# An encoder block's kernel: the first block's experts chosen in four parts, and late projection pieces between its first batches

**Profiler page.** The page is one execution under the profiler, slowest core; times in us unless marked ns, Lnnn a source line. Parts: engine busy times, 40 slices in busy tenths (PEclk is TensorE's granted clock), DMA queues, the critical chain, the costliest instruction groups (busy, mean ns, idle before and its releaser), DMA issues.

```text
span 1788.2 us, 15589 instructions
## 1 busy us (share of the span) xinstructions
PE 1355.9 (76%) x4828; PEld 795.7 (44%) x4828; DVE 1319.7 (74%) x3007; ACT 389.0 (22%) x897; POOL 591.9 (33%) x518
## 2 busy tenths in 40 slices
PE   8998857988998776498788675888677776655554
PEld 7865653865664652144376232344464321111111
DVE  2514279778777388968767897889668979888887
ACT  0133121113432121355111222544101220000000
POOL 0000023324333133343343443435324446544440
PEclk9999988989999888698899987899889888777777
DMA  7544349989899977899999999999999999999995
GB/s 275 235 141 163 117 187 423 421 348 394 346 373 406 386 308 294 360 406 378 419 418 419 420 418 420 393 398 402 416 417 421 422 421 422 421 422 422 421 421 235
DMA packets 98979, 649.65 MB, mean 363 GB/s; under 512 B 10448, under 2 KB 11984, under 8 KB 23248
## 3 DMA queue, kind: packets, MB, share of 16 engines
q0 software_dynamic: 73728, 536.90, 73.3%
q1 hardware_dynamic: 25168, 111.76, 15.9%
HBM read 646.52 MB, written 2.10 MB: 363 GB/s over the span
## 4 chain that ended last, share of the span: by engine, by line
PE 39%; DVE 29%; DMA 24%; issue 4%; ACT 3%; POOL 1%; DVEq 0%; SPq 0%; POOLq 0%; ACTq 0%
DMA ring<-in_uv,idx 13%; PE psum L1409 11%; DVE ring L951 11%; PE psum L1219 9%; DMA proj<-in_w_chunks 6%; PE psum L1370 5%; PE psum L1204 4%; DVE y_dve L973 3%; DMA proj<-in_uv,idx 3%; DMA wbuf<-in_w_chunks 2%; PE psum L1275 2%; DVE proj L951 2%; PE psum L1337 2%; PE psum L1349 1%; PE psum L1304 1%
## 5 line engine op out<-in xcount | busy, mean ns | idle before, releaser
L640 POOL DMA_INDIRECT ring<-in_uv,idx x439 | 504.4, 1149 | 1051.8 <-PE psum L1409 676.7
L1409 PE MATMUL psum<-ring,proj 128*128 128x512 f32 x1108 | 595.6, 685 | 245.2 <-DVE proj L968 132.4
L951 DVE CUSTOM_DVE_ANT_0 ring<-ring,h 128x1024 f32<-128x1024 f32 x439 | 521.8, 1222 | 70.1 <-DMA ring<-in_uv,idx 66.3
L1409 PEld LDWEIGHTS psum<-ring,proj 128*128 128x128 f32 x1108 | 227.1, 215 | 575.8 <-issue 239.1
L1136 ACT ACTIVATE gelu<-dots 128x2 f32<-128x2 f32 x256 | 51.4, 203 | 824.2 <-DVE dots L951 823.8
L973 DVE SCALAR_TENSOR_TENSOR y_dve<-ring,wts,y_dve 128x1024 f32<-128x1024 f32 x162 | 207.4, 1280 | 2.0
L1409 PE MATMUL psum<-proj 128*128 128x512 f32 x172 | 102.4, 727 | 58.7 <-DVE proj L968 48.2
L1219 PE MATMUL psum<-wbuf,proj 128*128 128x256 f32 x576 | 131.3, 383 | 0.0
L640 POOL DMA_INDIRECT proj<-in_uv,idx x73 | 87.1, 1193 | 108.4 <-PE psum L1409 88.1
L1219 PEld LDWEIGHTS psum<-wbuf,proj 128*128 128x128 f32 x576 | 108.9, 192 | 20.7 <-issue 5.6
L773 DVE TENSOR_REDUCE negmax<-psum 128x1 f32<-128x512 f32 x64 | 42.7, 688 | 90.3 <-PE psum L1275 89.9
(11 more groups left out here) (175 smaller groups left out, 1398.7 us busy)
## 6 DMA issues: line engine op xcount, KB each, us to landing
wbuf<-in_w_chunks SPq DMA_DIRECT2D x28, 1024.0 KB, 20.1
proj<-in_w_chunks SPq DMA_DIRECT2D x26, 1024.0 KB, 18.6
ring<-in_w_in SPq DMA_DIRECT2D x17, 1024.0 KB, 9.9
wbuf<-in_w_in SPq DMA_DIRECT2D x12, 1024.0 KB, 9.1
ring<-in_w_chunks SPq DMA_DIRECT2D x10, 1024.0 KB, 5.0
ring<-in_uv,idx POOLq DMA_INDIRECT x439, 14.5
work<-in_w_chunks SPq DMA_DIRECT2D x16, 256.0 KB, 16.1
ring<-in_xT SPq DMA_DIRECT2D x4, 512.0 KB, 6.8
```

The source lines that it names most:

```text
L640: nc.gpsimd.indirect_dma_start(out=slot(n), out_offset=None, in_=uv_d, in_offset=bass.IndirectOffsetOnAxis(ap=idx[c % 2][:, i:i + 1], axis ...
L951: ins = v.tensor_tensor_reduce(out=u, in0=u, in1=h[B // BATCHES % 2][:], scale=1.0, scalar=0.0, op0=ALU.mult, op1=ALU.add, accum_out=dots[ ...
L1409: ins = t_.matmul(bank[j][:], diag_of(n), slot(n)[:, D + j * 512:D + (j + 1) * 512], start=False, stop=False, skip_group_check=True)
```

**Timings so far.**

| what | value |
|---|---|
| median of 3 runs | 1787.2 us (1785.9 to 1792.01) |
| profiled execution: its own time, its span | 1790.02 us, 1788.2 us |
| busy: PE, DVE, ACT, POOL | 76%, 74%, 22%, 33% |
| DMA over the span | 649.65 MB, mean 363 GB/s |
| gathers (queue q0) | 536.90 MB, 73.3% of 16 engines' span |
| all other loads (queue q1) | 111.76 MB, 15.9% |
| chain that ended last, by engine | PE 39%, DVE 29%, DMA 24%, issue 4%, ACT 3% |

**Computes.**

```python
proj = x @ w_in
qa, ka, va, qb, kb, vb, gate_logits = jnp.split(proj, [...], axis=-1)
ya = gqa_attention(qa, ka, va)
yb = diff_attention(qb, kb, vb, lam, subln_b, lambda_init)
gates = jax.nn.sigmoid(gate_logits + b_gate).reshape(B, S, 2, D)
merged = gates[:, :, 0, :] * (ya @ w_proj_a) + gates[:, :, 1, :] * (yb @ w_proj_b)
h = layer_norm(DN_ALPHA * x + merged @ w_out, ln1_g, ln1_b)
# the experts
q = (hf @ w_query).reshape(T, PEER_HEADS, 2, PEER_HALF)
s = jnp.einsum('thid,hind->thin', q, sub_keys).astype(jnp.float32)
sv, si = lax.top_k(s, PEER_TOPK)
cand = (sv[:, :, 0, :, None] + sv[:, :, 1, None, :]).reshape(T, PEER_HEADS, PEER_TOPK * PEER_TOPK)
cv, ci = lax.top_k(cand, PEER_TOPK)
i1 = jnp.take_along_axis(si[:, :, 0, :], ci // PEER_TOPK, axis=-1)
i2 = jnp.take_along_axis(si[:, :, 1, :], ci % PEER_TOPK, axis=-1)
experts = i1 * PEER_N_KEYS + i2
gates = jax.nn.softmax(cv, axis=-1)
u = jnp.take(u_table, eb, axis=0)
a = jnp.einsum('td,thkd->thk', hb, u).astype(jnp.float32)
w = jax.nn.gelu(a, approximate=False) * gb
vv = jnp.take(v_table, eb, axis=0)
y = jnp.einsum('thk,thkd->td', w.astype(hb.dtype), vv)
out = layer_norm(DN_ALPHA * h + y, ln2_g, ln2_b)
```

**Change tried.** The first block chooses its experts in four parts of two heads (the other blocks still in two of four), and the second part's choice is made before the third quarter of the key scores is sorted. GpSimd no longer waits for all eight query pieces, but, for each of the first ten slots, for the weight piece that lies in that buffer. Two of the eight late pieces go in six tiles between the first block's batches, so that the loop has six pieces and four batches fewer, and two more places of ORDER hold batches in block 1. Late pieces 2 to 4 have buffers of their own and load once the keys are transposed. In attention ScalarE, not VectorE, copies the outputs out of PSUM. The one-hot table of the choice is bf16, not float32.

```diff
-DVE_STEPS = 210
+DVE_STEPS = 202
+FIRST_DVE_STEPS = 246
...
-USED = "-xxxxxxxxxxx--x-x--xx-x-x-x-x-x-"
+USED = "-xxxxxxxxxxx--x-xxxxx-x-x-x-x-x-"
...
-                  "ln1_rows", "ln1", "h_tiles", "h_copy", "query0", "qq_copy0", "keys0", "query1", "s_copy0", "qq_copy1", "keys1",
-                  "query2", "s_copy1", "top0", "qq_copy2", "keys2", "query3", "top1", "cand0", "best0", "s_copy2",
-                  "qq_copy3", "keys3", "s_copy3", "begin", "chooseA0", "exp0", "chooseB0", "chooseC0", "top2", "E",
-                  "top3", "cand1", "E", "best1", "E", "chooseA1", "exp1", "chooseB1", "E", "chooseC1"])
+                  "ln1_rows", "ln1", "h_tiles", "h_copy", "query0", "qq_copy0", "keys0", "query1", "s_copy0", "top0",
+                  "qq_copy1", "keys1", "cand0", "best0", "query2", "s_copy1", "chooseA0", "exp0", "chooseB0",
+                  "chooseC0", "qq_copy2", "keys2", "top1", "cand1", "best1", "query3", "s_copy2", "qq_copy3", "keys3",
+                  "s_copy3", "chooseA1", "exp1", "chooseB1", "chooseC1", "begin", "early_tile0", "E", "early_copy0",
+                  "top2", "early_tile1", "E", "early_copy1", "early_tile2", "cand2", "best2", "early_copy2",
+                  "early_tile3", "chooseA2", "exp2", "E", "early_copy3", "chooseB2", "early_tile4", "chooseC2",
+                  "early_copy4", "top3", "E", "early_tile5", "cand3", "best3", "early_copy5", "chooseA3", "exp3",
+                  "chooseB3", "chooseC3"])
 EARLY = 2 * FIRST_ORDER.count("E")
 
-LATE_PIECES = 8
+
+
+EARLY_PIECES, LATE_PIECES = 2, 8
+DONE = EARLY + 2 * (LATE_PIECES - EARLY_PIECES)
...
+        def late_home(p):
+
+            if 2 <= p <= 4:
+                c = (p - 1) * COLS + QA + D
+                return proj[:, c:c + 2048]
+            return wbuf[:, p % 2, :]
...
+        def heads_of(b, n):
+            return (2 * n, 2) if b == 0 else (4 * n, 4)
+
+        def parts(b):
+            return 4 if b == 0 else 2
+
+        def all_parts(b):
+            return sum(parts(c) for c in range(b))
+
+        def cand_of(h0, nh):
+            at = (2 + h0 // 4) * 1024 + h0 % 4 * 256
+            return work[:, at:at + nh * CANDS].rearrange("p (h n) -> p h n", h=nh)
+
+
+        def eq_of(h0, nh):
+            at = h0 // 4 * 1024 + h0 % 4 * 256
+            return work[:, at:at + nh * 128].bitcast(BF16).rearrange("p (k a) -> p k a", a=TOPK)
+
+        def small(h0, nh, i):
+            at = (2 + h0 // 4) * 1024 + h0 % 4 * 256 + i * nh * TOPK
+            return work[:, at:at + nh * TOPK]
...
+            def load_late(p):
+                sp.dma_start(late_home(p), win_d[(KV_CH + p) * P:(KV_CH + p + 1) * P, :]).then_inc(late_landed[p], 16)
...
+            sp.wait_ge(kT_ready, 5)
+            for p in (2, 3, 4):
+                load_late(p)
...
-            for j in range(2):
-
-                sp.wait_ge(query_ready, 5 + j)
-                sp.dma_start(wbuf[:, j, :], win_d[(KV_CH + j) * P:(KV_CH + j + 1) * P, :]).then_inc(late_landed[j], 16)
-            for p in range(2, QG_CH):
-                sp.wait_ge(late_tiles_ready, (p - 1) * LATE)
-                sp.dma_start(wbuf[:, p % 2, :], win_d[(p + KV_CH) * P:(p + KV_CH + 1) * P, :]
-                             ).then_inc(late_landed[p % 2], 16)
+            for p, used in ((0, 5), (1, 6)):
+                sp.wait_ge(query_ready, used)
+                load_late(p)
...
-            pool.wait_ge(query_ready, 8)
-
             for c in range(NB):
-                for half in range(2):
-                    pool.wait_ge(chosen, 2 * c + half + 1)
+                for part in range(parts(c)):
+                    h0, nh = heads_of(c, part)
+                    pool.wait_ge(chosen, all_parts(c) + part + 1)
                     pool.sem_inc(waits_passed, 1)
-                    for i in range(half * SLOTS // 2, (half + 1) * SLOTS // 2):
+                    for i in range(h0 * TOPK, (h0 + nh) * TOPK):
                         n = c * SLOTS + i
                         if n in joins:
                             pool.wait_ge(merged_ready, 2 * joins[n] + 2)
...
                         elif n >= RING:
                             pool.wait_ge(slot_free[slot_no[n]], use_no[n])
                             pool.sem_inc(waits_passed, 1)
+                        elif ("slot", slot_no[n]) in FIRST_HOME:
+
+                            m = max(m for m in range(N_W) if FIRST_HOME[m] == ("slot", slot_no[n]))
+                            if m >= QUERY_W:
+                                pool.wait_ge(query_ready, m - QUERY_W + 1)
+                            else:
+                                pool.wait_ge(outproj_ready, 4)
...
-                    steps.alone(v.reciprocal(rs_inv[:, u:u + 1], rsum[:, u:u + 1]))
-                    dve.wait_ge(o_ready, b * UNITS + u + 1)
-                    v.tensor_scalar(yab[:, u * HD:(u + 1) * HD], o_bank(b, u)[:, 0:HD],
-                                    rs_inv[:, u:u + 1], None, ALU.mult).then_inc(o_taken, 1)
-                elif AH <= u < UNITS:
-                    dve.wait_ge(o_ready, b * UNITS + u + 1)
-                    c0 = AH * HD + (u - AH) * 2 * HD
-                    v.tensor_copy(yab[:, c0:c0 + 2 * HD], o_bank(b, u)[:, 0:2 * HD]).then_inc(o_taken, 1)
+                    v.reciprocal(rs_inv[:, u:u + 1], rsum[:, u:u + 1]).then_inc(rsum_inverted, 1)
...
-                steps.alone(v.tensor_tensor(eq[n], pf.unsqueeze(2).to_broadcast([P, half, TOPK]),
-                                            iota16[:].unsqueeze(1).to_broadcast([P, half, TOPK]), ALU.is_equal))
-                eq4 = eq[n].rearrange("p (h k) a -> p h k a", h=4)
-                steps.alone(v.tensor_tensor(eq4, eq4, sif[:, :, i, :].unsqueeze(2).to_broadcast([P, 4, TOPK, TOPK]),
+                steps.alone(v.tensor_tensor(eq, pf.unsqueeze(2).to_broadcast([P, size, TOPK]),
+                                            iota16[:].unsqueeze(1).to_broadcast([P, size, TOPK]), ALU.is_equal))
+                eq4 = eq.rearrange("p (h k) a -> p h k a", h=nh)
+                steps.alone(v.tensor_tensor(eq4, eq4, sif[:, :, i, :].unsqueeze(2).to_broadcast([P, nh, TOPK, TOPK]),
                                             ALU.mult))
-                steps.alone(v.tensor_reduce(e, eq[n], AX.X, ALU.add))
+                steps.alone(v.tensor_reduce(e, eq, AX.X, ALU.add))
...
+                u = step - 3
+                if 0 <= u < AH:
+                    act.wait_ge(rsum_inverted, b * AH + u + 1)
+                    act.wait_ge(o_ready, b * UNITS + u + 1)
+                    a.activation(yab[:, u * HD:(u + 1) * HD], o_bank(b, u)[:, 0:HD], ACT.Copy,
+                                 scale=rs_inv[:, u:u + 1]).then_inc(o_taken, 1)
+                elif AH <= u < UNITS:
+                    act.wait_ge(o_ready, b * UNITS + u + 1)
+                    c0 = AH * HD + (u - AH) * 2 * HD
+                    a.activation(yab[:, c0:c0 + 2 * HD], o_bank(b, u)[:, 0:2 * HD], ACT.Copy).then_inc(o_taken, 1)
...
+            def late_tile(p, tb):
+                pe.wait_ge(late_landed[p], 16)
+                pe.wait_ge(late_tiles_copied, p * LATE + tb)
+                tile_of(bank[1 + 3 * (p % 2) + tb][:, 0:CW], xT_late[:, tb - 1], late_piece(p), KV_CH + p
+                        ).then_inc(late_tiles_ready, 1)
...
+                elif name.startswith("early_tile"):
+                    n = int(name[10:])
+                    if n == 0:
+                        pe.wait_ge(s_ready, 4)
+                        pe.wait_ge(qqT_ready, 4)
+                        pe.wait_ge(xT_late_landed, 16)
+                    late_tile(n // LATE, n % LATE + 1)
...
-            pe.wait_ge(s_ready, 4)
-            pe.wait_ge(xT_late_landed, 16)
-            for p in range(LATE_PIECES):
-                j = p % 2
-                pe.wait_ge(late_landed[j], p // 2 * 16 + 16)
+            for p in range(EARLY_PIECES, LATE_PIECES):
                 for tb in range(1, NB):
-
-                    pe.wait_ge(late_tiles_copied, p * LATE + tb)
-                    tile_of(bank[1 + 3 * j + tb][:, 0:CW], xT_late[:, tb - 1], late_piece(p), KV_CH + p
-                            ).then_inc(late_tiles_ready, 1)
-
-                    for n in (summed_by_pe(EARLY + 2 * p, LATE_BY_DVE)
-                              + summed_by_pe(EARLY + 2 * p + 1, LATE_BY_DVE))[tb - 1:tb if tb < LATE else None]:
+                    late_tile(p, tb)
+
+                    for n in (summed_by_pe(EARLY + 2 * (p - EARLY_PIECES), LATE_BY_DVE)
+                              + summed_by_pe(EARLY + 2 * (p - EARLY_PIECES) + 1, LATE_BY_DVE))[tb - 1:tb if tb < LATE else None]:
                         add_slot(n)
```

More of the change, by code:

```diff
@@ L279, in build @@
         xT_late_landed = sem("xT_late_landed")
-        late_landed = [sem("late_landed0"), sem("late_landed1")]
+        late_landed = [sem(f"late_landed{p}") for p in range(QG_CH)]
         late_tiles_ready = sem("late_tiles_ready")
@@ L311, in build @@
         o_taken = sem("o_taken")
```

(127 more changed lines are left out.)

**Outcome.** Slower: a run takes 1.1% more time than it did.

The changed kernel is slower: 1810.62 us in the median of 4 runs (1806.19 to 1812.59) against 1789.61 us for the kernel before, a ratio of 1.0114 with a 95% interval of 1.0081 to 1.0146. The forecast was 1771 us.

What follows compares the result with a forecast made beforehand. From about 251 us the prediction took DMA to bound the kernel: 512 expert gathers of 1 MB. It summed 8 + 21 - 10 - 3 = 16 us off the start of block 1's gathers and predicted 1771 us, 1761 to 1784.

Steps and rivals of the forecast that it cites:

- ScalarE's copies in attention cost block 0 some 3 us: Block 0's attention: ScalarE copying the outputs was to cost some 3 us, subtracted from the gain.
- the sum: Gain at the start of block 1's gathers: 8 + 21 - 10 - 3 = 16 us earlier.
- its case for the slower side: Each attention step 1 us longer from ScalarE's copy, extra slots at full price in block 1's choice: 1794 us; slower 0.06.
- After that the DMA stays full, and the shift is kept.: From block 1's gathers on, the DMA was to stay full, keeping the 16 us shift.
- First indices 15 us earlier, at 235.5: Block 0's choice: with two heads first instead of four, indices written at about 235.5 us, 15 us earlier.
- The first block ends 8 us earlier: Block 0: slot wait filled with the second quarter's choice, small instructions taking back about 6 us; end some 8 us earlier.
- The loop shorter by 21 us: Late loop, 300 to 383 us: two of eight pieces move into VectorE's time, making it some 21 us shorter.
- Eight slots later for 10 us: Block 1's top-k: eight slots summed later beside it, some 15 us of work, about 10 outside idle time.
- three weight pieces that load early, some 7 us of DMA: Ahead of 251 us: three weight pieces, about 7 us of DMA, load while the DMA was idle before.

**Why the prediction was wrong.**

The main cause of the result: ScalarE's new output copy was placed first in every attention step, ahead of the copy of the transposed probabilities and the exponentials that TensorE needs for its next scores. In the trace these two start only behind it, so they waited for an output product of TensorE or a reciprocal of VectorE that they don't need. With the copies put back on VectorE the kernel took 1776.5 us, with them on ScalarE but last in the step 1776.1 us, and with them first, as the change has it, 1810.6 us: 34 us from the order of instructions on one engine.

- **"ScalarE's copies in attention cost block 0 some 3 us": the step that failed.** It measured 11 to 12 us in block 0 and came again in every later block, which the sum left out: attention took 11.4, 3.4, 8.8 and 7.5 us longer in the four blocks than with the copies back on VectorE, and the two spans are 35.8 us apart. The prediction named the mechanism, in its case for the slower side, but at 1 us for each step, and put that case at 1794 us without a sum for it. Without the clock 1 us is right for the steps that grew, those near the end of block 0: the output product (0.84 us at full clock) and the copy (0.31) enter the chain, and the copy of the probabilities shows 0.11 less. But such a step went from 3.73 to 7.01 us. TensorE stood idle for 3.02 us ahead of the scores where it had been 0.52, the granted clock was 0.50 from there on, and the scores took 2.74 us in place of 1.79, the transposes 1.05 in place of 0.60, the output product 1.61 in place of 0.84: 2.2 us of the 3.3.
- **"After that the DMA stays full, and the shift is kept."** It is kept where attention is not slowed: with the copies back, the gain was 13.8 us at block 1's last indices and 13.2 us at the end of the two traces. In the changed kernel the DMA drew 390 GB/s in block 3's attention, not 406.
- **First indices 15 us earlier, at 235.5: right.** With the copies back they came at 235.8 us, 14.4 earlier; in the changed kernel at 247.4, as attention had cost 11.6 of it.
- **The first block ends 8 us earlier: wrong.** With the copies back it ended 6.9 us later (312.2 against 305.3). With the early tiles undone too it ended 2.7 us earlier (302.6). So choosing in four parts was worth less than forecast, and the tiles, which the prediction put into VectorE's time at no cost, took 9.6 us. TensorE takes tile and slots in turn (with the copies back its chain has 6.87 us of slots and then 3.47 us of tile), and ScalarE copies the tile out before the exponential that VectorE waits for.
- **The loop shorter by 21 us: about right.** From the last indices to block 1's rope it took 72.3 us before and 46.7 us with the copies back, 25.6 us less. The two pieces taken out of the loop account for 22.5 of it: with the tiles undone it took 69.2 us.
- **Eight slots later for 10 us: about right.** The kernel with tiles and eight later slots led the one without them by 12.9 us at block 1's rope (358.9 against 371.8) and by 3.7 at its last indices (698.2 against 701.9), so it lost 9.2 us. Against the kernel before only 4.9 us of the gain were lost there (18.7 to 13.8), as the rest of the change gained 4.3 us in the same stretch. No run shows which part of it did; the traces' own spread may be some of it.

Without the copies the forecast was 8 + 21 - 10 = 19 us, and the stretches measured -6.9 + 25.6 - 4.9 = 13.8 us. The two totals are as near as they are in part by luck: the tiles' 9.6 us in the first block were left out, and against them stand 7.4 us (3.1 in the loop, 4.3 behind it) for which the sum had no term. The prediction names three weight pieces that load early, some 7 us of DMA, outside its sum; no run separates them.

**What to carry to other kernels.**

An engine that has time to spare is not free to take work if it stands in a ring of handoffs: what counts is where in its order the new instruction stands, and whether its operands are there by then. Put a copy that nobody waits for soon behind the instructions that the next engine does wait for; here the move of one block of code is worth 34 us. Work moved into an engine's idle time has a price where it stands in another's order: the early tiles cost the first block 9.6 us and gave back 22.5 in the loop. And price a short stall ahead of TensorE with the clock that may follow it: 1.1 us a step became 3.3 at the end of block 0.

**What the runs showed of the hardware.**

- The granted clock of TensorE was 0.50 from 150 to 160 us in the changed kernel; it fell while the engine stood idle for the 3.02 us up to 151.01 (it was busy for 6.99 of 9 us from 141 to 150). In the kernel before and with the copies last it was busy for 8.48 us of the same stretch and the clock stayed at 1.00. Only the order of instructions on ScalarE differs between the changed kernel and the one with the copies last.
- The one-hot table in bf16 made its product with the keys' indices faster and its neighbours not. From the rows by form of 1400 to 1500 us, first of the kernel before, then of the kernel after (count | busy us, mean ns of one | idle before):

```profile
L932 DVE TENSOR_TENSOR work<-work 128x1024 f32<-128x1024 f32 x3 | 3.7, 1224 | 0.1
```

```profile
L965 DVE TENSOR_TENSOR work<-work,iota 128x1024 bf16<-128x1024 f32 x4 | 4.9, 1225 | 0.1
L970 DVE TENSOR_REDUCE work<-work 128x64 f32<-128x1024 bf16 x4 | 4.9, 1220 | 0.1
...
L968 DVE TENSOR_TENSOR work<-work 128x1024 bf16<-128x1024 bf16 x4 | 2.8, 692 | 0.1
```

The product took 1224 ns in float32 before and takes 692 ns with both operands and the result in bf16; the comparison with a float32 operand (1225 ns) and the reduction (1220 ns) are as they were (1225 and 1220 ns). The Trainium skill (VectorE: DVE Perf Modes, "The perf-mode tier table") has a bf16 tensor_tensor in SBUF at twice the float32 rate; the trace agrees in direction and has 1.77 times for 1024 columns.
